# Norms turned by a diagonal of roots, and output projections whose rows are split one stage earlier

## The edit

In the new norm stage the tiles aren't scaled before they are turned: TensorE multiplies the raw tile by a 128 x 128 diagonal matrix of the roots, which turns and scales at once. The gains, now one number per partition, are turned once on TensorE and applied as the scale of the two operations that split the turned bank. The tiles go in two groups of four, each with squares and a root chain of its own. GpSimd starts with the weights once the last mean squares are there. Stages nf and ne become one, in which the first norm is applied in place (`rescale`) and the squares are taken again on ScalarE. The last stage nz keeps the old form. In the stages ahead of "we" and "wr" the first eight of the sixteen row tiles are loaded and split, by ScalarE and GpSimd, within the last pair of heads and the last retention head; "wr" also gets its first two weight slots ahead. The wait for the stored rows moves from the end of the stage to ScalarE in the next. ScalarE's loop over the retention heads is written out.

```diff
...
+    def turn_norm_stage(stage, segments, hi, lo, src=None, resident=None, save=None, ahead=None, opening=True,
+                        beside=None, diagonal=None, pre=None):
...
+        GROUPS = (range(0, TT // 2), range(TT // 2, TT))
+        GT_ = TT // 2
...
+                if save is not None:
+                    if pre is not None:
+                        sp.wait_ge(rescaled.sem, rescaled.at(TT))
+                    sp.dma_start(save.rearrange("(t p) d -> p t d", p=P), xt[:]).then_inc(stored.sem, 16)
+                    sp.wait_ge(stored.sem, stored.at(16))
...
+                    w_open_pool(pool, w)
+                    pool.wait_ge(mean_sq.sem, mean_sq.at(LAST + 2))
+                    for u in range(w.slots):
+                        w_split(pool, w, 0, per, u, fresh=True)
...
+                def squared_again(t):
+                    ss, v, ln, r, q = group_stat(2 + t // GT_)
+                    act.wait_ge(rescaled.sem, rescaled.at(t + 1))
+                    act.wait_ge(squares.sem, squares.at(TT // 2 * ns + t))
+                    nc.scalar.activation(junk[:], xt[:, t, :], ACT.Square, accum_out=ss[:, 0, t % GT_:t % GT_ + 1])\
+                        .then_inc(squares.sem, 1)
+                squared(0)
+                chain(0)
+                act.wait_ge(gain_turned.sem, gain_turned.at(1))
+                nc.scalar.activation(gains[:], bank(7)[:, 0:NK], ACT.Copy).then_inc(gain_out.sem, 1)
+                squared(1)
+                act.wait_ge(gain_out.sem, gain_out.at(1))
+                if pre is not None:
+                    chain(1)
+                    for t in range(GT_):
+                        squared_again(t)
+                    chain(2)
+                    squared_again(4)
+                    squared_again(5)
+                for n in range(2 * NK):
+                    if n == 1:
+                        if pre is not None:
+                            squared_again(6)
+                            squared_again(7)
+                        chain(LAST + 1)
+                    act.wait_ge(turned.sem, turned.at(n + 1))
+                    nc.scalar.activation(hi[place(n)], bank(n), ACT.Copy, scale=gains[:, n % NK:n % NK + 1])\
+                        .then_inc(hi_done.sem, 1)
...
+                def diagonals(g):
+                    ss, v, ln, r, q = group_stat(LAST + g)
+                    for i, t in enumerate(GROUPS[g]):
+                        for s in range(ns):
+                            last = nc.vector.tensor_scalar(scaled[:, t, s, :], ident[:], r[:, s, i:i + 1], None,
+                                                           ALU.mult)
+                        last.then_inc(normed.sem, 1)
+                def rescale(t):
+                    ss, v, ln, r, q = group_stat(t // GT_)
+                    nc.vector.scalar_tensor_tensor(out=xt[:, t, :], in0=xt[:, t, :],
+                                                   scalar=r[:, 0, t % GT_:t % GT_ + 1], in1=pre_gains[:],
+                                                   op0=ALU.mult, op1=ALU.mult).then_inc(rescaled.sem, 1)
+                def lo_of(n):
+                    k = n % NK
+                    dve.wait_ge(hi_done.sem, hi_done.at(n + 1))
+                    nc.vector.scalar_tensor_tensor(out=lo[place(n)], in0=bank(n), scalar=gains[:, k:k + 1],
+                                                   in1=hi[place(n)].bitcast(F32), op0=ALU.mult, op1=ALU.subtract)\
+                        .then_inc(lo_done.sem, 1)
+                squared(0)
+                chain(0)
+                if pre is None:
+                    diagonals(0)
+                squared(1)
+                if pre is not None:
+                    dve.wait_ge(table_in.sem, table_in.at(16))
+                    for t in range(4):
+                        rescale(t)
+                    chain(1)
+                    rescale(4)
+                    mean_again(0)
+                    rescale(5)
+                    chain(2)
+                    diagonals(0)
+                    rescale(6)
+                    rescale(7)
+                dve.wait_ge(gain_out.sem, gain_out.at(1))
+                for n in range(2 * NK):
+                    if pre is not None and n == 1:
+                        mean_again(1)
+                    if n == min(3, NK - 1):
+                        chain(LAST + 1)
+                        diagonals(1)
+                    lo_of(n)
...
+                pe.wait_ge(gain_in.sem, gain_in.at(16 * ns))
+                nc.tensor.transpose(bank(7)[:, 0:NK], gain_rows[:], ident[0:NK, 0:NK]).then_inc(gain_turned.sem, 1)
+                pe.wait_ge(gain_out.sem, gain_out.at(1))
+                for n in range(2 * NK):
+                    g, k = divmod(n, NK)
+                    if n >= 8:
+                        pe.wait_ge(lo_done.sem, lo_done.at(n - 7))
+                    for i, t in enumerate(GROUPS[g]):
+                        if k == 0:
+                            if src is not None:
+                                pe.wait_ge(tile_in[t // 2].sem, tile_in[t // 2].at(16))
+                            pe.wait_ge(normed.sem, normed.at(t + 1))
+                        last = nc.tensor.matmul(bank(n)[:, i * P:i * P + P], xt[:, t, k * P:k * P + P],
+                                                scaled[:, t, segment_of(k), :], start=True, stop=True)
+                    last.then_inc(turned.sem, 1)
...
+                sp.wait_ge(split_hi.sem, split_hi.at(6 * total))
+                sp.wait_ge(split_lo.sem, split_lo.at(4 * total))
+                for m in y_stored:
+                    sp.wait_ge(m.sem, m.at(16 * rounds))
+                rows_load(sp, (QN[:], KN[:]))
...
+                        if not nxt:
+                            for k in (2 * g, 2 * g + 1):
+                                rows_lo(pool, (QN[:], KN[:]), k)
...
+                        if not nxt and n % 3 == 2:
+                            rows_hi(act, (QN[:], KN[:]), n // 3)
...
-                for m in y_stored:
-                    act.wait_ge(m.sem, m.at(16 * total))
...
+    READY = KT
+    def rows_load(sp, buffers):
+        for k in range(READY):
+            if k >= 2:
+                sp.wait_ge(lo_done.sem, lo_done.at(k - 1))
+            sp.dma_start(buffers[k % 2], YT[k, :, :]).then_inc(y_raw[k % 2].sem, 16)
+    def rows_hi(act, buffers, k):
+        act.wait_ge(y_raw[k % 2].sem, y_raw[k % 2].at(16 * (k // 2 + 1)))
+        nc.scalar.activation(UH[:, k, :], buffers[k % 2], ACT.Copy).then_inc(hi_done.sem, 1)
+    def rows_lo(pool, buffers, k):
+        pool.wait_ge(hi_done.sem, hi_done.at(k + 1))
+        nc.gpsimd.tensor_tensor(UL[:, k, :], buffers[k % 2], UH[:, k, :].bitcast(F32), ALU.subtract)\
+            .then_inc(lo_done.sem, 1)
...
-                            if from_dram:
-                                pe.wait_ge(lo_done.sem, lo_done.at(k + 1))
+                            if from_dram and k >= READY:
+                                pe.wait_ge(lo_done.sem, lo_done.at(k - READY + 1))
...
+                if before_loads is not None:
+                    before_loads(act)
                 if from_dram:
-                    y_load(0)
-                    for k in range(ktiles):
+                    y_load(READY)
+                    for k in range(READY, ktiles):
...
+                sp.wait_ge(stored.sem, stored.at(16 * 2))
+                rows_load(sp, ROWS)
+                sp.wait_ge(w_lo.sem, w_lo.at(RET_HEADS * per + w.slots))
+                for u in range(w.slots):
+                    for dst, src in after(0, u)(w.raw[:, u, :]):
+                        sp.dma_start(dst, src).then_inc(w_raw[u].sem, 16)
...
+                for k in range(READY):
+                    rows_lo(pool, ROWS, k)
+                w_open_pool(pool, w)
+                pool.wait_ge(dense_done.sem, dense_done.at(24 * RET_HEADS))
+                for u in range(w.slots):
+                    pool.wait_ge(w_raw[u].sem, w_raw[u].at(RET_HEADS * per // w.slots * 16 + 16))
+                    pool.sem_inc(w_go.sem, 1)
+                    nc.gpsimd.tensor_copy(w.hi[:, u, :], w.raw[:, u, :]).then_inc(w_hi.sem, 1)
+                    pool.wait_ge(w_hi.sem, w_hi.at(RET_HEADS * per + u + 1))
+                    nc.gpsimd.tensor_tensor(w.lo[:, u, :], w.raw[:, u, :], w.hi[:, u, :].bitcast(F32),
+                                            ALU.subtract).then_inc(w_lo.sem, 1)
...
-                with act.Fori(0, RET_HEADS) as it:
+                for it in range(RET_HEADS):
...
+                        if it == RET_HEADS - 1:
+                            rows_hi(act, ROWS, i)
                     act.wait_ge(y_out.sem, y_out.at(TT * it + TT))
                     act.dma_start(YT[bass.ds(it * NV, NV), :, :].rearrange("a p t -> p a t"), yT[:])\
                         .then_inc(stored.sem, 16)
-                act.wait_ge(stored.sem, stored.at(16 * RET_HEADS))
...
-        norm_stage("nf", [(0, D, final_norm_g)], resident=X, in_place=True)
```

(61 more changed lines are left out.)

134 lines of the change are left out of this document (131 added, 3 removed).

## The computation

```python
def rmsnorm(x, g):                      # rms_norm is the same
    y = x * lax.rsqrt(jnp.mean(x * x, axis=-1, keepdims=True) + EPS)
    return y * g
...
u = rmsnorm(h, attn_norm_g)             # stage n1, then attention "sb"
... rmsnorm(c_q, q_a_norm_g), rmsnorm(c_kv, kv_a_norm_g)           # stage nc
mixed = concat([rmsnorm(o_sb, sb_out_norm_g), rmsnorm(o_mla, mla_out_norm_g)])   # stage no
h = h + mixed @ w_o
h = h + square(relu(rmsnorm(h, mlp_norm_g) @ w_up)) @ w_down       # stages nm, mlp
x = rmsnorm(h, final_norm_g)                                       # stage nf
z = rms_norm(x, even_norm) @ even_w_in                             # stages ne, even
x = x + concat([ya * silu(ga), yb * silu(gb)]) @ even_w_out        # stage we, 2048 rows of weights
z = rms_norm(x, odd_norm) @ odd_w_in                               # stages nr, ret
x = x + (head_group_norm(retention(q, k, v)) * silu(g)) @ odd_w_out    # stage wr
return rms_norm(x, final_norm_2)                                   # stage nz
```

## The kernel as it stood

| what | value |
|---|---|
| TensorE busy | 3625.0 us (92%) |
| VectorE, ScalarE, GpSimd busy | 1722.5, 1310.4, 1361.6 us |
| norm stage nm: first squares on VectorE, last turning matmul | 777.2 us, 811.1 us |
| norm stage nf: first squares, start of last scaling | 1512.7 us, 1527.8 us |
| norm stage ne: first squares, last turning matmul | 1529.4 us, 1558.5 us |
| norm stage nr: first squares, last turning matmul | 2949.4 us, 2978.0 us |
| end of the last matmul before "we", its first matmul | 2759.0 us, 2771.6 us |
| end of the last matmul before "wr", its first matmul | 3716.4 us, 3734.5 us |
| square of a 128 x 1024 tile, ScalarE and VectorE | 1.06 + 0.19 us, 1.23 + 0.08 us |
| high part of a 128 x 1024 tile on ScalarE (line 2366) | 1.06 us |
| low part of a 128 x 1024 tile on GpSimd (line 475) | 2.48 us |
| low part of a 128 x 512 bank on VectorE (line 388) | 0.69 us |
| 16 turning matmuls of 128 x 128 in ne | 3.59 us |
| granted TensorE clock, mean; 1508 to 1530 us; 2946 to 2990 us | 0.95; 0.70; 0.77 |

### Profiler output for the unedited kernel

The page is one execution under the profiler, slowest core; times in us unless marked ns, Lnnn a source line. Parts: engine busy times, 40 slices in busy tenths (PEclk is TensorE's granted clock), DMA queues, the critical chain, the costliest instruction groups (busy, mean ns, idle before and its releaser), DMA issues. The chain is left out here.

```text
span 3936.4 us, 47774 instructions
## 1 busy us (share of the span) xinstructions
PE 3625.0 (92%) x17072; PEld 2946.5 (75%) x17072; DVE 1722.5 (44%) x3164; ACT 1310.4 (33%) x2413; POOL 1361.6 (35%) x797
## 2 busy tenths in 40 slices
PE   5997787889999996999999999997898999999797
PEld 4776666778888885788888888886777776868486
DVE  4666455243333335355565565555314323241422
ACT  3777243010111112355555665555101202021210
POOL 3120210232333331466556666665223121313031
PEclk8998788989999997999999999998999999999898
DMA  3000200311111103352333442220513120202141
GB/s 96 22 6 6 52 31 16 98 50 49 50 49 50 50 27 85 39 60 49 49 56 51 34 41 36 38 38 17 176 37 108 33 68 24 75 23 69 59 155 70
DMA packets 201811, 210.75 MB, mean 54 GB/s; under 512 B 12432, under 2 KB 156048, under 8 KB 201632
## 3 DMA queue, kind: packets, MB, share of 16 engines
q1 hardware_dynamic: 179760, 148.85, 17.6%
q10 hardware_dynamic: 21872, 59.32, 4.2%
HBM read 176.62 MB, written 31.52 MB: 53 GB/s over the span
## 5 line engine op out<-in xcount | busy, mean ns | idle before, releaser
L520 PE MATMUL ps<-all_u_hi,kept_w_hi 128*128 128x512 f32 x1824 | 733.1, 402 | 19.3 <-POOL kept_w_lo L475 14.2
L524 PE MATMUL ps<-all_u_hi,kept_w_lo 128*128 128x512 f32 x1824 | 716.3, 393 | 0.0
L523 PE MATMUL ps<-all_u_lo,kept_w_hi 128*128 128x512 f32 x1824 | 715.0, 392 | 0.0
L473 POOL CAST kept_w_hi<-kept_w_raw 128x1024 fp32r<-128x1024 f32 x122 | 135.6, 1111 | 1498.6 <-PE ps L520 851.8
L1172 POOL TENSOR_SCALAR even_probs<-even_probs,even_stat 128x128 f32<-128x128 f32 (+7 forms) x256 | 451.8, 1772 | 307.4 <-DVE even_stat L1588 306.9
L520 PEld LDWEIGHTS ps<-all_u_hi,kept_w_hi 128*128 128x128 f32 x1824 | 348.0, 191 | 83.5 <-POOL kept_w_lo L475 14.3
L524 PEld LDWEIGHTS ps<-all_u_hi,kept_w_lo 128*128 128x128 f32 x1824 | 345.9, 190 | 74.7
L523 PEld LDWEIGHTS ps<-all_u_lo,kept_w_hi 128*128 128x128 f32 x1824 | 346.9, 190 | 63.4
L1593 DVE TENSOR_TENSOR even_probsT_lo<-ps,even_probsT_hi 128x512 fp32r<-128x512 f32 (+3 forms) x384 | 196.1, 552 | 262.2 <-ACT even_probsT_hi L1428 261.2
L475 POOL TENSOR_TENSOR kept_w_lo<-kept_w_raw,kept_w_hi 128x1024 fp32r<-128x1024 f32 x122 | 302.0, 2475 | 9.8
L1419 ACT ACTIVATE even_probs<-even_probs,even_stat 128x128 f32<-128x128 f32 (+7 forms) x256 | 199.0, 778 | 301.8 <-DVE even_stat L1582 301.8
(11 more groups left out here) (418 smaller groups left out, 7398.1 us busy)
## 6 DMA issues: line engine op xcount, KB each, us to landing
kept_w_raw<-in_even_w_in_dram SPq DMA_DIRECT2D x64, 512.0 KB, 8.3
kept_w_raw<-in_odd_w_in_dram SPq DMA_DIRECT2D x48, 512.0 KB, 3.7
kept_w_raw<-in_w_up_dram SPq DMA_DIRECT2D x16, 512.0 KB, 4.0
mlp_w_raw<-in_w_up_dram SPq DMA_DIRECT2D x16, 512.0 KB, 4.0
kept_w_raw<-in_w_down_dram SPq DMA_DIRECT2D x16, 512.0 KB, 3.5
mlp_w_raw<-in_w_down_dram SPq DMA_DIRECT2D x16, 512.0 KB, 3.5
scratch_h<-residual SPq DMA_DIRECT2D x2, 4096.0 KB, 18.9
even_bias<-scratch_negc ACTq DMA_DIRECT2D x16, 512.0 KB, 6.4
```

The lines of the kernel that those rows point to most:

```text
L473: nc.gpsimd.tensor_copy(w.hi[:, s, :], w.raw[:, s, :]).then_inc(w_hi.sem, 1)
L520: ins = nc.tensor.matmul(dst, lh, rh, start=first, stop=False)
L523: nc.tensor.matmul(dst, lh, rl, start=False, stop=False)
L524: return nc.tensor.matmul(dst, ll, rh, start=False, stop=last)
```

## Measured

The kernel now needs 1.1% less time.

The changed kernel takes 3890.04 us, the median of four runs (3888.66 to 3901.68), against 3935.48 us for the kernel before on the same chip. The ratio is 0.989 with a 95% interval of 0.9877 to 0.9902: faster, by about 45 us. The profiled execution took 3888.66 us, its span is 3886.9 us, 49.5 us less than before.

The account below looks back on a forecast made before the run. The prediction took TensorE's standing still at the norms, where VectorE sets the pace, and ahead of the two projections as the bound. 41 + 10 + 16 - 8 = 59 us saved gave 3875 us, range 3852 to 3900 us.

Parts of the forecast that it names:

- TensorE's idle time at norms and projections is what counts: Whole kernel: TensorE is busy 92% of the span, keeps its matmul weight, so its standing still there decides.
- 41 us for the five norms: Norms n1, nc, no, nm, nr: diagonals replace VectorE's scaling and half groups start TensorE some 3 us sooner; 41 us saved.
- 10 us for joining two norms: Between MLP and even layer: joining nf and ne removes a root chain, squares, scaling and border; 49 us become 37 to 40.
- The feared store: Joined norm: the 4 MB store may start only after all tiles are rescaled, about 19 us in, then takes another 19 us.
- 16 us at the starts of the two projections: Waits shrink at we from 12.6 to about 4 us, at wr from 18.1 to about 10 us; 16 us saved together.
- 8 us lost to the row work: High parts on ScalarE and low parts on GpSimd cost 7 us in the last pair and 1 us in retention.
- The 7 us charged to the last pair of heads: Last pair: eight high parts (8.5 us, ScalarE) and eight low parts (20 us, GpSimd, which also scales probabilities) cost 7 us.
- the forecast of about 10 us for the rest of the wait: At wr: about 10 us remain, as GpSimd must finish the last row and two 3.7 us weight slots after the last head.
- The strongest way to a slower kernel: Row work stalls last pair's softmax and last head by 57 us, joined norm's store and late splits eat gains: 3945 us; slower 0.02.

## Review

### Why the prediction was right, and where it was too high

The forecast was 3875 us, 59 us saved; measured were 3890.04 us, 45 us saved in the medians and 49.5 us between the two traces. The direction and the main mechanism were right, and the time lies in the stated range. The main cause of the outcome is the new norm form: with the five plain norms put back in the old form, and everything else as changed, the kernel took 3917.9 us, 28 us more than the changed one. Stretches are counted here from the first product of one stage to the first product of the next.

- **TensorE's idle time at norms and projections is what counts.** Right. The two stretches with nothing of the change in them differ by 0.2 us each between the two traces (for the first attention that is chance: it varied by 14 us among eight traces of the same code), and 49.4 of the 49.5 us lie in the stretches that the change touches.
- **41 us for the five norms.** Wrong in size: 26.5 us by the stretches. That is 9.6 us at n1 (ahead of the first attention), 1.8 at nc (its latent rows), 1.7 at no (ahead of w_o), 6.7 at nm (ahead of the MLP) and 6.7 at nr (ahead of retention), against 12, 4, 7, 9 and 9 forecast. The step that failed let GpSimd's work cost nothing new. The splits of the next weights on GpSimd, released by the second mean squares, fall on VectorE's second root chain and diagonals: operations of 0.16 us lasted up to 2.2 us, and TensorE stood still between its groups, for 3.7 us in the short norm no. With the splits held back until those diagonals were written the kernel took 3875.8 us, 14 us less, and the five stretches were 39 us shorter than before the change, near the 41 (15.3, 1.9, 5.2, 9.2 and 7.7 us), though 2.8 us of that came back in the MLP, which began at a granted clock of 0.69 instead of 1.00. That this time is also the forecast's 3875 us is luck: other steps missed in both directions. A smaller part is that the forecast counted the time taken off VectorE, while TensorE itself needs 0.92 us for a bank of four turned blocks at the full clock and 1.5 us at a granted clock of 0.62, as in no.
- **nc** has no long work of GpSimd beside its second root chain. There GpSimd's two long operations of 2.32 and 5.63 us go with VectorE's first squares, of 2.53 and 5.65 us, before the change and after it, and the new form took nothing from them. That it is GpSimd's doing in nc was read from the equal durations and not tried.
- **10 us for joining two norms.** The stretch gave 10.0 us, but not for the reasons given. 8.2 us lie in the norms, and the other 1.8 in the MLP ahead of them, which took 1.6 us more again in another trace of the same code. With the two norms apart again, the second in the new form, the time between the MLP's last products and the next layer grew by only 1.1 us, no more than it varied with the joined stage. The joined stage still scales eight tiles on VectorE in series with the squares, so the gain is the new form's. The feared store was harmless: it started 19.0 us into the stage, as forecast, but landed after 12.5 us and not 19, before the norm's end.
- **16 us at the starts of the two projections, 8 us lost to the row work.** The net of 8 us came out as 10 us when rows and weights ahead were taken back (3900.4 us), all of it at the last projection wr. At the even layer's projection we the wait was forecast to fall from 12.6 to about 4 us and fell to 10.3: GpSimd did the last two rows and then 7.3 us of weight splits that had been done earlier before the change. The 7 us charged to the last pair of heads were 3.5 (2.1 to 3.5 us in five traces): the same stretch at its end took 54.4 us against 50.9 before, and 50.9 again without the row work. So at we nothing was gained; that the whole stretch to we came out 2.2 us shorter lies within what it varies with the same code (3.7 us). At wr the forecast of about 10 us for the rest of the wait was close to the 8.4 us measured, and for the same reason. With the weights split before the last rows the kernel took 3883.7 us, and the retention with its tail became 5.4 us shorter, so the order in GpSimd's queue is shown as the cause at wr. At we the wait fell to 6.4 us by the same edit, but only 2.1 us of the stretch came back.
- **The strongest way to a slower kernel** did not occur: of 57 us of stalls the row work brought 3.5 us in the last pair, and none in the last retention head, whose last 100 matmuls took 34.8 us with it and without it.

### What to carry to other kernels

When work is taken off the engine that sets the pace of a stage, ask what the next engine's pace is, at the clock it will be granted there, and size the gain from that one. A side engine that is released by a semaphore in the middle of a critical chain of tiny operations can cost more than its work: release it behind the chain. And work that is moved ahead of a stage border into the queue of a side engine must not stand in front of what that border already waits for; it also has a price where it lands, which is read from that place and not from the length of the whole stage.

### What the runs showed of the hardware

- VectorE's operation on 4 numbers per partition, usually 0.16 us, lasted 2.20 us beside a GpSimd subtraction of a 128 x 1024 tile, and ended with it (778.78 and 778.75 us). None of the 78 low parts, which read PSUM, took over 0.752 us. The Trainium skill, SBUF — State Buffer, section "Who interferes with whom", says that a VectorE instruction with two inputs in SBUF contends with a GpSimd instruction that reads SBUF, that one in a 2-port mode contends as well, and that one with at most one SBUF input outside those modes doesn't. By that rule the stretched multiplication (two inputs in SBUF) waits and the low part (one in PSUM, one in SBUF) doesn't, and the trace agrees. Operations with one tensor input were stretched too: one on four numbers per partition lasted 2.20 us in no, and one of nm's diagonals 2.36 us instead of 0.28. Whether these ran in a 2-port mode no run here shows.
- Turning and scaling by a diagonal issues two matmuls where turning against the identity issued one (128 against 64 in a full norm), yet a pair took nearly the same time as the one did: eight banks of four blocks took 7.38 us at a clock of 1.00, 0.23 us a block, and 16 turned blocks 3.59 us in ne before, 0.22 us each.
- The granted clock in the turning of no's first group was 0.62, in the first group of nr 0.72, in its second group, behind the turning of the first, 1.00. Over the whole of nr it was 0.68 in the kernel before (2948 to 2980 us, TensorE busy for 13.4 of 32.0 us) and is 0.87 now (2916.0 to 2941.4 us, busy for 17.8 of 25.4 us).
- TensorE stood still for 5.7 us ahead of the MLP with the splits held back and for 1.8 us in the changed kernel; the granted clock of the MLP's first 10 us was 0.69 and 1.00, and the MLP took 2.8 us more. In another kernel with 1.8 us of standing still it was 0.83, so not all of that is the wait's.
- The stage sb, the same code in all kernels, took between 373.2 and 387.1 us in eight traces; why stays open. That is more than several of the effects above, so totals alone could not have told them apart.
